# Expert rows of U and V side by side in one table: one gather of 8 KB rows into a ring of 8 slots, worked in groups of four

**Profile.** One profiled execution on the slowest core, in us unless ns is written; L12 is line 12 of the kernel. 1 busy time (PEld: TensorE's weight loads), 2 busy tenths in 40 slices (PEclk: granted clock), 3 DMA queues, 4 the chain that ended last, 5 costly groups with the idle time before them and its releaser, 6 DMA issues.

```text
span 3360.6 us, 34011 instructions
## 1 busy us (share of the span) xinstructions
PE 2932.9 (87%) x7424; PEld 1424.7 (42%) x7424; DVE 2398.5 (71%) x5988; ACT 588.5 (18%) x797; POOL 2222.9 (66%) x2120
## 2 busy tenths in 40 slices
PE   8999799998999999998979899877777777777777
PEld 7887444443444444443434444332333333333233
DVE  5555688867677767776777888867766766776764
ACT  4764101101222221111010111001110111111110
POOL 0000467777777777777677777777777777777775
PEclk9999899999999999999989999988988888888888
DMA  5223699999999999999999999999999999999997
GB/s 193 90 84 124 241 334 391 386 385 351 367 392 390 395 365 380 394 384 394 330 411 393 399 382 400 368 375 389 396 394 381 398 389 380 399 393 383 379 385 296
DMA packets 323022, 1181.25 MB, mean 351 GB/s; under 512 B 35840, under 2 KB 35840, under 8 KB 322944
## 3 DMA queue, kind: packets, MB, share of 16 engines
q0 software_dynamic: 294912, 1073.87, 83.2%
q1 hardware_dynamic: 25872, 98.62, 7.8%
q10 hardware_dynamic: 2160, 7.87, 0.6%
HBM read 1171.82 MB, written 8.39 MB: 351 GB/s over the span
## 4 chain that ended last, share of the span: by engine, by line
PE 62%; DMA 11%; DVE 9%; issue 7%; POOL 6%; DVEq 3%; ACT 1%; POOLq 0%; ACTq 0%; SPq 0%
PE ps L888 37%; PE ps L682 12%; DMA u_area<-peer_u_dram,id_now 11%; PE ps L691 6%; DVE u_area L1273 4%; POOL u_area L363 4%; PE ps L785 3%; DVEq L1279 2%; POOL v_rows L363 2%; PE ps L706 1%; DVE diag L1286 1%; PE ps L751 1%; PE ps L824 0%; PE ps L823 0%; PE ps L866 0%
## 5 line engine op out<-in xcount | busy, mean ns | idle before, releaser
L888 PE MATMUL ps<-v_rows,diag 128*128 128x512 f32 x4096 | 1926.6, 631 | 378.6 <-DVE diag L1286 378.5
L1273 DVE CUSTOM_DVE_ANT_0 u_area<-u_area,x_now 128x1024 f32<-128x1024 f32 x1024 | 1234.5, 1225 | 441.5 <-DMA u_area<-peer_u_dram,id_now 413.6
L888 PEld LDWEIGHTS ps<-v_rows,diag 128*128 128x128 f32 x4096 | 823.4, 203 | 1457.3 <-issue 1064.2
L363 POOL DMA_INDIRECT v_rows<-peer_v_dram,id_now x1024 | 1140.6, 1114 | 387.4 <-issue 275.6
L363 POOL DMA_INDIRECT u_area<-peer_u_dram,id_now x1024 | 1065.0, 1040 | 356.9 <-issue 256.4
L546 ACT ACT_TABLE_LOAD x98 | 125.7, 1283 | 1159.9 <-DVE hdot L1273 1147.3
L682 PE MATMUL ps<-x_area,w_area 128*128 128x512 f32 x640 | 279.9, 592 | 0.0
L1286 DVE TENSOR_SCALAR diag<-ident,wact 128x128 f32<-128x128 f32 x1024 | 220.9, 308 | 36.4 <-PE ps L888 20.3
L376 POOL CAST id_now<-ids 128x16 uint32 (+1 forms) x64 | 15.4, 241 | 349.1 <-DVE ids L1254 348.9
L682 PE MATMUL ps<-v_area,w_area 128*128 128x512 f32 (+1 forms) x512 | 221.4, 585 | 0.0
L682 PEld LDWEIGHTS ps<-x_area,w_area 128*128 128x128 f32 x640 | 121.0, 190 | 149.2 <-issue 149.2
(11 more groups left out here) (165 smaller groups left out, 1895.5 us busy)
## 6 DMA issues: line engine op xcount, KB each, us to landing
w_area<-w_mix_dram SPq DMA_DIRECT2D x64, 512.0 KB, 6.6
w_area<-w_q_dram SPq DMA_DIRECT2D x32, 576.0 KB, 7.1
u_area<-peer_u_dram,id_now POOLq DMA_INDIRECT x1024, 6.6
v_rows<-peer_v_dram,id_now POOLq DMA_INDIRECT x1024, 6.5
w_area<-w_gb_dram SPq DMA_DIRECT2D x16, 640.0 KB, 5.7
w_area<-w_v_dram SPq DMA_DIRECT2D x16, 512.0 KB, 8.8
w_area<-w_out_dram SPq DMA_DIRECT2D x16, 512.0 KB, 8.2
ln_gb<-ln_dram SPq DMA_DIRECT2D x10, 512.0 KB, 12.5
```

The source lines that it names most:

```text
L363: eng.indirect_dma_start(ring[s], None, table, bass.IndirectOffsetOnAxis(ap=id_now[:, par, c * RING + s:c * RING + s + 1], axis=0)).then_i ...
L888: mm = eng.matmul(ps[:, j, :], diag[:, s, :], v_ring[s][:, j * HALF:(j + 1) * HALF], start=False, stop=False, skip_group_check=True)
L1273: eng.tensor_tensor_reduce(u_ring[s], u_ring[s], x1_now[:, :], 1.0, 0.0, ALU.mult, ALU.add, hdot[:, c, s:s + 1]).then_inc(u_used, 1)
```

**Starting point.**

| what | us |
|---|---|
| time, median of 3 (lowest, highest) | 3359.3 (3356.57, 3365.38) |
| profiled execution, span | 3360.6 |
| PE busy | 2932.9 (87%) |
| VectorE (DVE) busy | 2398.5 (71%) |
| GpSimd (POOL) busy | 2222.9 (66%) |
| ScalarE (ACT) busy | 588.5 (18%) |
| gathers' DMA queue | 1073.87 MB in 294,912 packets, 83.2% of 16 engines' span |

**Task.**

```python
def peer(x, wq, sub_keys, u_tab, v_tab):
    ...
    q = (xt @ wq).reshape(t, PEER_HEADS, 2, D_HALF).astype(jnp.float32)
    scores = jnp.einsum('thpd,hpnd->thpn', q, sub_keys.astype(jnp.float32))
    s1, i1 = lax.top_k(scores[:, :, 0], TOPK)
    s2, i2 = lax.top_k(scores[:, :, 1], TOPK)
    cand_s = (s1[..., :, None] + s2[..., None, :]).reshape(t, PEER_HEADS, TOPK * TOPK)
    cand_i = (i1[..., :, None] * N_KEYS + i2[..., None, :]).reshape(t, PEER_HEADS, TOPK * TOPK)
    top_s, pos = lax.top_k(cand_s, TOPK)
    idx = jnp.take_along_axis(cand_i, pos, axis=-1)
    gate = jax.nn.softmax(top_s, axis=-1).astype(x.dtype)
    ...
        u_sel = u_tab[ib]
        h = jnp.einsum('thkd,td->thk', u_sel, xb)
        act = jax.nn.gelu(h) * gb
        return jnp.einsum('thk,thkd->td', act, v_tab[ib])
```

**Change tried.** U and V become one table of 16,384 rows of 8 KB. One gather brings both rows of an expert into one slot of a single ring of 8 slots (1 MB each, the SBUF of the two rings before). A slot is free for its next gather only when the matmuls of its V half are done. Gelu and diagonals are worked in groups of four slots (QUAD), in the same chunk as their dots: the first group's diagonals come after the fifth dot, the second group's after the eighth. The product of gelu and gate is made inside the diagonal's instruction.

```diff
-            def gather(ring, landed, table, used, par, g, c, s):
-                wait_alone(eng, used, g * (2 * RING) + (c * RING + s + 1))
-                eng.indirect_dma_start(ring[s], None, table, bass.IndirectOffsetOnAxis(
-                    ap=id_now[:, par, c * RING + s:c * RING + s + 1], axis=0)).then_inc(landed[s], 16)
...
-            def head(par, g, first=False):
+            def gather(par, g, c, s):
+                wait_alone(eng, v_used, g * (2 * RING) + (c * RING + s + 1))
+                eng.indirect_dma_start(uv_ring[s], None, peer_uv, bass.IndirectOffsetOnAxis(
+                    ap=id_now[:, par, c * RING + s:c * RING + s + 1], axis=0)).then_inc(uv_in[s], 16)
+
+            def head(par, g):
...
-                gather_u(par, g, 0)
-                if first:
-                    gather_v(par, g, 0)
-                    gather_u(par, g, 1)
-                else:
-                    gather_v(1 - par, g - 1, 1)
-                    gather_u(par, g, 1)
-                    gather_v(par, g, 0)
+                for c in range(2):
+                    for s in range(RING):
+                        gather(par, g, c, s)
...
             def gelu(g, c):
-                wait_alone(eng, u_used, g * (2 * RING) + (RING * (c + 1) + RING))
-                eng.activation(hact[:, c, :], hdot[:, c, :], ACT.Gelu_apprx_tanh).then_inc(gelu_done, 1)
+                for s in range(0, RING, QUAD):
+                    wait_alone(eng, dot_done, g * (2 * RING) + (c * RING + s + QUAD))
+                    eng.activation(hact[:, c, s:s + QUAD], hdot[:, c, s:s + QUAD], ACT.Gelu_apprx_tanh
+                                   ).then_inc(gelu_done, 1)
...
-            def dots(g, c):
+            def dot(g, c, s):
+                eng.wait_ge(uv_in[s], g * 32 + 16 * (c + 1))
+                eng.tensor_tensor_reduce(u_ring[s], u_ring[s], x1_now[:, :], 1.0, 0.0, ALU.mult, ALU.add,
+                                         hdot[:, c, s:s + 1]).then_inc(dot_done, 1)
+
+            def diagonals(g, c, s0):
+                wait_alone(eng, gelu_done, g * (2 * RING // QUAD) + (c * RING + s0) // QUAD + 1)
+                for s in range(s0, s0 + QUAD):
+                    eng.wait_ge(v_used, g * (2 * RING) + (c * RING + s + 1))
+                    eng.tensor_scalar(diag[:, s, :], ident[:, :], hact[:, c, s:s + 1],
+                                      gates[:, bass.ds(g * TOPK + (c * RING + s), 1)], ALU.mult, ALU.mult
+                                      ).then_inc(diag_ready, 1)
+
+            def slots(g, c):
                 for s in range(RING):
-                    eng.wait_ge(u_in[s], g * 32 + 16 * (c + 1))
-                    eng.tensor_tensor_reduce(u_ring[s], u_ring[s], x1_now[:, :], 1.0, 0.0, ALU.mult, ALU.add,
-                                             hdot[:, c, s:s + 1]).then_inc(u_used, 1)
-
-            def diagonals(g, c):
-                wait_alone(eng, gelu_done, g * 2 + (c + 1))
-                eng.drain()
-                eng.tensor_tensor(wact[:, :], hact[:, c, :], gates[:, bass.ds(g * TOPK + c * RING, RING)],
-                                  ALU.mult)
-                eng.drain()
-                for s in range(RING):
-                    eng.wait_ge(v_used, g * (2 * RING) + (c * RING + s + 1))
-                    eng.tensor_scalar(diag[:, s, :], ident[:, :], wact[:, s:s + 1], None, ALU.mult
-                                      ).then_inc(diag_ready, 1)
+                    dot(g, c, s)
+                    if s == QUAD:
+                        diagonals(g, c, 0)
+                diagonals(g, c, QUAD)
...
-                dots(g, 0)
-                if not first:
-                    diagonals(g - 1, 1)
+                slots(g, 0)
                 if phase is not None:
                     phase(step)
                 if chosen:
                     select(g + LEAD)
-                dots(g, 1)
-                diagonals(g, 0)
+                slots(g, 1)
...
-        "peer_u": a["peer_u"][0],
-        "peer_v": a["peer_v"][0],
+        "peer_uv": np.concatenate([a["peer_u"][0], a["peer_v"][0]], axis=1),
```

More of the change, by code:

```diff
@@ L61 @@
 LEAD = 1
+QUAD = 4
 CONV = 4
@@ L90, with build @@
 assert max(A4_FIRST_MM[A1_FROM - 1]) == QT
-def build(nc, x, x_t, w_mix, w_gb, w_v, w_out, w_q, ws_t, bs, chan_d, ln_d, peer_u, peer_v, x1_d, out):
+def build(nc, x, x_t, w_mix, w_gb, w_v, w_out, w_q, ws_t, bs, chan_d, ln_d, peer_uv, x1_d, out):
     with ExitStack() as ctx:
@@ L102, in build @@
         ring_at = -(-nc.sbuf_base // 32) * 32
-        u_area, v_rows = sb("u_area", [P, RING, D]), sb("v_rows", [P, RING, D])
+        uv_area = sb("uv_area", [P, RING, 2 * D])
         x1_next, x1_now = sb("x1_next", [P, D]), sb("x1_now", [P, D])
@@ L122, in build @@
         x1t = v_area[:, :].rearrange("p (k t) -> p k t", k=KT)
-        u_ring = [u_area[:, s, :] for s in range(RING)]
-        v_ring = [v_rows[:, s, :] for s in range(RING)]
+        uv_ring = [uv_area[:, s, :] for s in range(RING)]
+        u_ring = [uv_area[:, s, 0:D] for s in range(RING)]
+        v_ring = [uv_area[:, s, D:2 * D] for s in range(RING)]
         diag = sb("diag", [P, RING, P])
@@ L161, in build @@
         hact = sb("hact", [P, 2, RING])
-        wact = sb("wact", [P, RING])
         ident = sb("ident", [P, P])
@@ L204, in build @@
         id_copied = sem("id_copied")
-        u_in = [sem(f"u_in{s}") for s in range(RING)]
-        v_in = [sem(f"v_in{s}") for s in range(RING)]
-        u_used, v_used = sem("u_used"), sem("v_used")
+        uv_in = [sem(f"uv_in{s}") for s in range(RING)]
+        dot_done, v_used = sem("dot_done"), sem("v_used")
         gelu_done, diag_ready = sem("gelu_done"), sem("diag_ready")
@@ L357, in _ @@
                               ).then_inc(masks, 1)
-            def gather(ring, landed, table, used, par, g, c, s):
-                wait_alone(eng, used, g * (2 * RING) + (c * RING + s + 1))
-                eng.indirect_dma_start(ring[s], None, table, bass.IndirectOffsetOnAxis(
-                    ap=id_now[:, par, c * RING + s:c * RING + s + 1], axis=0)).then_inc(landed[s], 16)
-            def gather_u(par, g, c):
-                for s in range(RING):
[L368 to L372, removed]
-            def head(par, g, first=False):
+            def gather(par, g, c, s):
[3 more added lines that the diff above has]
+            def head(par, g):
                 wait_alone(eng, ids_ready, g + 1)
@@ L379, in head @@
                 wait_alone(eng, id_copied, g + 1)
-                gather_u(par, g, 0)
-                if first:
-                    gather_v(par, g, 0)
-                    gather_u(par, g, 1)
-                else:
-                    gather_v(1 - par, g - 1, 1)
-                    gather_u(par, g, 1)
-                    gather_v(par, g, 0)
+                for c in range(2):
+                    for s in range(RING):
+                        gather(par, g, c, s)
             eng.wait_ge(o_mm, 2 * BPH)
-            head(0, 0, first=True)
+            head(0, 0)
             head(1, 1)
@@ L394, in _ @@
                 head(1, gg2 * 2 + 1)
-            gather_v(1, NG - 1, 1)
             for s in range(RING):
-                eng.wait_ge(v_in[s], 16 * 2 * NG)
+                eng.wait_ge(uv_in[s], 16 * 2 * NG)
         @block.scalar
@@ L885, in head @@
                         eng.wait_ge(diag_ready, g * (2 * RING) + (c * RING + s + 1))
-                        eng.wait_ge(v_in[s], g * 32 + 16 * (c + 1))
+                        eng.wait_ge(uv_in[s], g * 32 + 16 * (c + 1))
                         for j in range(2):
@@ L954, in _ @@
             eng.sem_inc(sc_ev, 2)
-            eng.sem_inc(u_used, RING)
             eng.memset(halo[:, :, :], 0.0)
@@ L1327, in _, with head @@
             gate(0)
-            def head(g, phase=None, step=0, chosen=True, first=False):
-                dots(g, 0)
-                if not first:
-                    diagonals(g - 1, 1)
+            def head(g, phase=None, step=0, chosen=True):
+                slots(g, 0)
                 if phase is not None:
@@ L1357, in first_block @@
                 for k in range(HEADS):
-                    head(BPH * HEADS * h + k, phase, 2 * k, first=(h == 0 and k == 0))
+                    head(BPH * HEADS * h + k, phase, 2 * k)
             def channel_tile(c):
@@ L1398, in _ @@
                 head(g, chosen=False)
-            diagonals(NG - 1, 1)
             finish(NBLK - 2)
```

**Forecast.** It took the transfers to bound the kernel: 32 heads x 3 us plus 32 heads x 1.5 us make 144 us lost, less some 15 us for cheaper packets, giving 3490 us, range 3290 to 3650 us.

**Effect.** Slower: a run takes 22.4% more time than it did.

The changed kernel takes 4111.97 us (median of 4; 4104.97 to 4118.82), against 3360.66 us before on the same chip: a ratio of 1.2236, 95% interval 1.2207 to 1.2266, so 751 us slower.

What follows compares the result with a forecast made beforehand.

Steps and rivals of the forecast that it cites:

- The transfers bound the kernel, and GpSimd's halved work gains nothing.: Tail: 16 DMA engines busy throughout at 386 GB/s; removing half the gathers, about 1.04 us of GpSimd each, relieves no limit.
- Holding time is what is added; a loop of 21 to 22.4 us a chunk against 21.7 has no slack.: Slot held 14.5 us from landing through matmul; with refetch, 21 to 22.4 us against the transfers' 21.7 us a chunk.
- not 2 us: In the holding time, a slot's own expert matmuls on PE were put at 2 us.
- 1.5 was forecast: Loss of 1.5 us a head in the part without the other sublayer's pieces, counted over 32 heads.
- 3 us a head in the first half, as VectorE has other pieces and PE hardly any idle time.: First half: VectorE also has the other sublayer's pieces, PE is busy 43.00 of 43 us; loss 3 us over 32 heads.
- the sum 144 us: Total loss over the kernel: 32 heads x 3 us + 32 heads x 1.5 us, before the saving of some 15 us.
- The choice of experts puts the first group back by about 2 us a head.: Between the chunks, choosing the next experts takes 6.4 us of VectorE and delays the first group by about 2 us a head.
- Some 15 us less for cheaper packets.: Whole kernel: cheaper packets were to take some 15 us off the 144 us loss.
- the strongest rival of the forecast: Transfers reach 410 GB/s with 8 KB rows in all stretches, ring keeps up: 160 us less, 3200 us; chance of faster 0.25.

**Why the direction was right and the size far off.**

**The main cause.** The changed kernel is 751 us (22%) slower because an expert's U row now holds its slot until the matmul of its V row, with one ring of eight such slots, while PE's in-order stream has pieces of the other sublayer ahead of those matmuls. In the places shown such a piece waits for something (a convolution of VectorE, a copy of ScalarE) that comes behind all eight dots of the same chunk. Until the eighth row has landed and that work is done, no slot is freed, no gather is issued, and the transfers run dry: in one such place PE waited 14.40 us, GpSimd 24.76 us, and the DMA engines were 6% busy at 14 GB/s over 12 us. Putting the chunk's expert matmuls ahead of the piece, with nothing else changed, gave 493 us back (4112 to 3619). Fetching U and V into two rings again, with PE's order left as it is, gave 623 us back (4112 to 3489). With two rings PE's order was worth only 68 us (3489 to 3421, single runs), so it is the two together that cost most of it. With both undone, 3421 us are 56 us above the kernel before (3364 us in that comparison).

**"The transfers bound the kernel, and GpSimd's halved work gains nothing."** Only half shown. GpSimd's busy time fell from 2223 to 1143 us, and the kernel did not gain. But the step read GpSimd's load from its busy time alone, 76% in the tail. The gaps between two gathers, 0.3 us each, are not in it. In 400 us of the kernel before's tail GpSimd was busy for 304.26 us, and its own list of waits adds up to the rest: 75.6 us of gaps, 11.6 us in gaps of at most 0.3 us put down to PE, and 8.8 us for its own copy of the indices.

```profile
2700.00:3100.00 400.00, 300.17 (x594) 126.16 (x593) 280.09 (x646) 43.28 (x59) 304.26 (x304) 0.86 1.00 388
POOL v_rows L363 <- issue: 40.5, 133, 0.3
POOL u_area L363 <- issue: 35.1, 115, 0.3
POOL u_area L363 <- POOL id_now L376: 8.8, 9, 1.0
POOL u_area L363 <- PE ps L888: 6.7, 22, 0.3
POOL v_rows L363 <- PE ps L888: 4.9, 16, 0.3
```

So GpSimd never stood still there for a slot: its issuing filled the tail just as the DMA share did, and no run tells which of the two set the pace. The step also gives a head 33.6 MB; it is 16.8 MB (1073.87 MB over 64 heads), and the 43.5 us given for it belong to 16.8 MB at 386 GB/s.

**"Holding time is what is added; a loop of 21 to 22.4 us a chunk against 21.7 has no slack."** The loop runs from a slot's landing through dots, diagonal and matmul to its next landing; 21.7 us is what a chunk's transfers need. Right that holding time costs, and near in the loop's length: from one burst of matmuls to the next but one, a head of the changed kernel takes 45.27 us in the tail, where the retrieval runs alone, so 22.6 us a chunk. The price was mis-sized, as the steps below show. The timeline there:

```profile
3500.71 15.48 PE L876 MATMUL ps<-uv_area,diag 128*128 128x512 f32 x32 [6.41 <-DVE diag L1267]
...
3504.99 1.09 POOL L363 DMA_INDIRECT uv_area<-peer_uv_dram,id_now  x1 [8.94 <-PE ps L876]
...
3521.33 1.23 DVE L1259 CUSTOM_DVE_ANT_0 uv_area<-uv_area,x_now 128x1024 f32<-128x1024 f32 x1 [0.60 <-DMA uv_area<-peer_uv_dram,id_now]
...
3522.68 1.12 DVE L1267 TENSOR_SCALAR diag<-ident,hact,gates 128x128 f32<-128x128 f32 x4
3523.15 16.21 PE L876 MATMUL ps<-uv_area,diag 128*128 128x512 f32 x32 [6.96 <-DVE diag L1267]
```

The first slot is released and fetched again 4.3 us after the burst's begin, not 2 us: PE was idle before it and is granted a mean 0.62 of its clock in the burst's first 4 us, which is between its levels of 1.2 and 2.4 GHz. The next burst waits for the fifth dot, made some 16 us after that gather. But with the first group's diagonals taken after the fourth dot instead, the tail's blocks stayed the same (372 and 374 us; ScalarE's wait came in its place), so this loop is not shown to set the pace.

Blocks of eight heads in the tail take 28 us more than before, 3.5 us a head, where 1.5 was forecast. Three steps make it up, as means of the two blocks in which the retrieval runs alone: the changed order of work with two rings +20 us (346 to 365); the joined slot, filled by two gathers, +38 us (to 404), 4.8 us a head; one gather in place of two -31 us (to 373). So joining the slots cost three times the forecast in the tail, and the single gather, for which the forecast had 15 us over the whole kernel, hid most of it; that the forecast was off by no more than about two in the tail is luck. One wait shows in the trace at each block's start: PE's seed, which begins the block's sum in PSUM, waits 10.86 us for ScalarE to take out the block's result, against 1.26 us before. ScalarE in turn waits 11.60 us there for the former result's store. With two rings and the same order of work the seed waits 1.3 to 1.5 us in these blocks.

**"3 us a head in the first half, as VectorE has other pieces and PE hardly any idle time."** This is the step that failed, and it made the sum 144 us in place of 751. The five blocks with pieces lost 690 us over 40 heads, 17 us a head. (The sum counted 32 such heads, where the kernel has 40; with 40 and 24 it would be 156 us, so that slip is small.) The forecast added engines' loads and never followed the order: which instruction of each engine stands ahead of the one that frees a slot, and what that one waits for. The diff and the listing showed it: PE runs `phase` before a chunk's matmuls; VectorE and ScalarE run theirs behind all of the chunk's dots.

**"The choice of experts puts the first group back by about 2 us a head."** Not borne out: with most of it left out in two blocks they took 378 and 376 us instead of 374 and 372, though that run fetched other rows.

**"Some 15 us less for cheaper packets."** Too little, as far as the runs can tell; no row of the kernel before gave this term. The same joined slots filled by two gathers of 4 KB rows took 4326 us, so one gather of 8 KB rows saves 214 us of that. Part of it may be GpSimd's halved work and not the packets: in that run's tail GpSimd stood still for 49 us of 400. In the changed kernel's tail a slot of 1 MB lands every 2.48 us when gathers are waiting, 423 GB/s; the kernel before reached 407 to 418 GB/s in many stretches of 5 us of its tail. So the strongest rival of the forecast, 410 GB/s in all stretches, had hold of something true: the rate can be had, but the ring could not keep the gathers coming.

The parts, as steps from one kernel to the next: the changed order of work with two rings and 4 KB rows +129 us (3359 to 3489); joining the two rows' slot +837 us (to 4326); one gather of 8 KB instead of two of 4 KB -214 us (to 4112). The order in which the steps are taken matters, as the 493 and 68 us above show. Not tried: one gather of 8 KB rows with a way to release the U half early, which would also tell the row's length from the number of gathers; and the turned order in the kernel before as it stands, where diagonals come one chunk late and PE's pieces have to stay first.

The Trainium skill's page "DMA: Bandwidth & Descriptors" says in its section "Anatomy of one DMA — SWDGE (gpsimd) path" that the DMA engines themselves wait for no semaphore and that the issuing sequencer does all the waiting before a transfer goes out. The trace fits this: GpSimd stood for 24.76 us at a wait for PE, and once the gathers issued before had landed, the DMA engines were down to 14 GB/s.

**What to carry to other kernels.**

Before joining two buffers with different lifetimes, write down for each engine, in program order, what stands between a slot's landing and its release; a buffer that is released late is only as good as the slowest in-order neighbour ahead of its consumer. Where a side job shares the consumer's engine, put it behind the matmuls that free the ring, or make sure that its inputs don't wait for the very rows that the ring is holding. A gain in transfer rate shows only where gathers are always ready to go. When an engine's load is read, count the gaps between its instructions too: GpSimd at 76% busy had no time left.

**What the chip showed beside this.**

- A gather keeps GpSimd for the same time whatever its size: the median was 938 ns for 1 MB in the changed kernel's tail and 940 and 957 ns for 512 KB (U and V) before, with a gap of 0.30 us to the next one. At 1.24 us each, gathers of 512 KB come to 423 GB/s at most, an estimate from these two times; the mean gather took longer (1040 ns for U and 1114 ns for V over the whole kernel before), and the tail held 386 GB/s.

- The changed kernel moved somewhat more where gathers were queued. In stretches of 5 us of the tail with a DMA share of 0.99 or more, the median was 421 GB/s (at most 433) with 8 KB rows, from 3300 to 3720 us, and 405 (at most 418) in the kernel before, from 2640 to 3300 us. Whether that is the row's length or GpSimd's fewer gathers is open here too. Joined slots with 4 KB gathers moved 334 GB/s over 400 us at a share of 0.92, where the changed kernel had 365 at the same share. One such stretch of the changed kernel and one of the kernel before:

```profile
3495.00:3500.00 5.00, 0.00 (x0) 0.00 (x0) 2.15 (x3) 1.49 (x2) 0.94 (x1) 0.69 1.01 424
...
2650.00:2655.00 5.00, 5.00 (x9) 2.11 (x8) 4.43 (x13) 0.00 (x0) 3.99 (x4) 0.66 1.02 407
```

The Trainium skill's page "DMA: Bandwidth & Descriptors" puts the ceiling of the SBUF side at 435 GB/s and says that for transfers from HBM a limit of about 358 GB/s for each core binds first (section "Bandwidth", "Where 436 GB/s comes from"); the same section has about 358 GB/s as what each core gets when both cores of an HBM domain stream. The runs here, with one core at work, stay under the first figure in stretches of 5 us and are above the second, so the second does not hold for a core alone; the measurement decides.

- The clock that a burst of matmuls finds decides when its first slot comes free. The burst at 3500.71, after 6.41 us without a matmul, had a mean granted clock of 0.62 in its first 4 us, and the next gather began 4.28 us after it. The burst at 1291.88, before which PE had already run four matmuls, had 1.00, and the next gather began after 2.71 us. This is no cost of the change alone: in the kernel before, the burst at 2819.41, after 4.97 us of waiting, had 0.50 in its first 4 us.

```profile
3500.71:3504.71 4.00, 4.00 (x6) 1.89 (x7) 2.53 (x6) 0.00 (x0) 0.00 (x0) 0.62 1.01 426
1291.88:1294.59 2.71, 2.71 (x8) 1.27 (x7) 0.00 (x0) 0.00 (x0) 0.00 (x1) 1.00 0.00 0
...
2819.41:2823.41 4.00, 4.00 (x5) 1.84 (x6) 3.40 (x15) 0.62 (x2) 2.96 (x4) 0.50 1.01 398
```
